# Inverse roots of the query and key rows on GpSimd instead of ScalarE and VectorE, in an encoder layer on one core

## The chip, the cores and the metric

One core of one Trainium2 chip runs the whole kernel. The metric is the device time of one launch in microseconds. Five engines with instruction queues of their own work side by side: TensorE (PE; its weight loads are PEld), VectorE (DVE), ScalarE (ACT), GpSimd (POOL) and SyncE (SP, which here only issues DMAs). Each engine runs its own queue strictly in the order in which the program was written; between engines there are only semaphores.

## The reference

One layer of a hybrid encoder, with the same weights on two groups of rows (256 and 512 tokens, together six tiles of 128 rows). After a normalisation and one wide projection, four heads of gated linear attention and four of differential attention run beside each other; their results are projected back and added, and a layer of 16 experts (each chooses its own rows) follows. What the change touches is the normalisation of the queries and keys of the differential heads:

```python
def rms_norm(x, gain):
    y = xf * lax.rsqrt(jnp.mean(xf * xf, axis=-1, keepdims=True) + RMS_EPS)
    return y * gain

q = q.reshape(B, T, DIFF_HEADS, 2, DIFF_DH)          # 8 maps of 64 channels a row
k = k.reshape(B, T, DIFF_HEADS, 2, DIFF_DH)
q = apply_rope(rms_norm(q, qn_g)) * (DIFF_DH ** -0.5)
k = apply_rope(rms_norm(k, kn_g))
```

Each row of 512 query channels, and each row of 512 key channels, so needs eight inverse roots of a mean of 64 squares.

## The kernel before

The program is written out by hand, one function for each engine, and that order is what runs. It has three stages: the projections with both attentions up to about 390 us, the choice of rows for the experts up to about 440 us, and the experts' weights, 384 tiles of 1 MB, up to the end.

The change lies in the loop over `BODY` = 24 steps. Step i works on head h = i // 6 of the linear attention and on row tile t = i % 6 of projection slice h + 2: on PE a unit of 24 products of 128x512 (a float32 product is made of three, lines 655 to 657). The slices of steps 0 to 5 and 12 to 17 hold the queries and keys of the differential heads; `rotary(i)` numbers their twelve row tiles v = 0 to 11. For such a tile each engine does, in its own place in the step:

- ACT squares the 512 columns out of PSUM (`squares`, L1131), DVE sums them to eight (`sum_squares`, L1558).
- ACT takes the logarithm and the exponential (`root_qk`, L1138 and L1139), and DVE refines the result with three instructions (`inverse_roots`, L1570 to L1572).
- ACT scales the eight maps of the row out of PSUM into `yr` (`rows_scaled`, L1147, eight instructions). POOL multiplies the swapped halves with the sine table (`swap_halves`, L544, two instructions), DVE multiplies with the cosine table (`cosine_half`, L1580) and adds both (`rope_add`, L1564), and PE transposes the sum (L702).

In the same steps the linear attention of the next head is prepared: ACT computes exponentials (L1168 to L1171), POOL does `last_minus` (L550), `state_factors` (L556) and `inter_queries` (L560), and DVE `query_factors` (L1518), `key_factors` (L1521), masks and carried sums (L1549). PE's scores of the next head (L725) wait for `key_factors`.

At the last tile of a slice (steps 5, 11 and 17, below a handover) the next slice's weights are split: ACT writes the high part into `wih` (`high_parts`, L1088, eight instructions), DVE the low part (`low_parts`, L1457, eight). There is one `wih` buffer, so ACT waits for the last product of the old slice, and PE waits for the first high and low part before it starts the new one.

Of the kernel before, what the change touches and what calls it, by code (L numbers as in the profile page):

```python
# [14 lines left out]
ACT = mybir.ActivationFunctionType  # L15
# [5 lines left out]
P = 128  # L21
# [6 lines left out]
HEADS = 4  # L28
# [112 lines left out]
def build(nc, a, y_prompt, y_sample, h2_prompt, h2_sample):  # L141
    ctx = ExitStack()
    with ctx:
# [13 lines left out]
        def at(name, off, shape, dt=F32):  # L157
# [75 lines left out]
        eps = at("eps", 224768, [P, 1])  # L233
# [45 lines left out]
        s_sq, s_sumq, s_rtq, s_inv, s_swap, s_t1, s_rope = (sem(n) for n in  # L279
            ("squares_qk", "sums_qk", "root_qk", "inverse_roots_qk", "swapped_half", "cosine_half", "roped"))  # L280
# [238 lines left out]
        def _(pool):  # L519
# [10 lines left out]
            pool.memset(eps[:], EPS).then_inc(s_eps, 1)  # L530
            ch.link(pool.memset(states[:], 0.0))
            pool.memset(Ssb[:], 0.0).then_inc(s_zero, 1)

# [32 lines left out]
            for i in range(BODY):  # L566
                h, t = i // NT + 1, i % NT
                if rotary(i) is not None:
                    swap_halves(rotary(i))
                if h < HEADS and t == 2:  # L570
                    last_minus(h)
                if h < HEADS and t == 3:
                    state_factors(h)
                if h < HEADS and t == 5:
                    inter_queries(h)

# [491 lines left out]
        def _(act):  # L1068
# [65 lines left out]
            def root_qk(v):  # L1134
                b8 = 8 * (v % 2)
                act.wait_ge(s_sumq, v + 1)
                out = st[:, 40 + b8:48 + b8]
                ch.link(act.activation(out, st[:, 24 + b8:32 + b8], ACT.Ln, scale=1.0 / DK, bias=eps[:, 0:1]))  # L1138
                act.activation(out, out, ACT.Exp, scale=-0.5).then_inc(s_rtq, 1)  # L1139

# [94 lines left out]
            for i in range(BODY):  # L1235
# [16 lines left out]
                if rotary(i) is not None:  # L1252
                    root_qk(rotary(i))
# [196 lines left out]
        def _(dve):  # L1450
# [104 lines left out]
            def sum_squares(v):  # L1555
                b8 = 8 * (v % 2)
                dve.wait_ge(s_sq, v + 1)
                dve.tensor_reduce(st[:, 24 + b8:32 + b8], yr[v % 2][:].rearrange("p (m c) -> p m c", m=8),  # L1558
# [6 lines left out]

            def inverse_roots(v):
                b8 = 8 * (v % 2)
                root, sums, work = st[:, 40 + b8:48 + b8], st[:, 24 + b8:32 + b8], st[:, 168 + b8:176 + b8]
                dve.wait_ge(s_rtq, v + 1)
                ch.link(dve.scalar_tensor_tensor(work, sums, DK * EPS, root, ALU.add, ALU.mult))  # L1570
                ch.link(dve.scalar_tensor_tensor(work, work, -0.5 / DK, root, ALU.mult, ALU.mult))
                dve.scalar_tensor_tensor(root, work, 1.5, root, ALU.add, ALU.mult).then_inc(s_inv, 1)  # L1572
# [429 lines left out]
```

## Time and profile before

| | us |
|---|---|
| three runs | 1530.59, 1531.45, 1532.46 |
| median | 1531.45 |
| span of the profiled execution, first to last instruction | 1529.8 |
| PE busy in it | 1501.1 |
| DVE, ACT, POOL busy | 1247.9, 1091.5, 169.4 |

The profiled execution has no time of its own beside its span; the span lies 0.8 us under the lowest run. All times of day below are us from the start of that span. A row of a timeline gives the start, the duration, the engine, the line, the operation, what it writes and reads, and in brackets how long the engine was idle before and what ended that.

### The profile page before, as it was taken

How to read it: one execution, taken by the hardware profiler on the slowest of the kernel's cores; microseconds unless marked ns; L12 is line 12 of the kernel's file. 1: busy time of each engine (PE TensorE's matmuls, PEld its weight loads, DVE VectorE, ACT ScalarE, POOL GpSimd, SP SyncE). 2: the span in 40 equal slices, each digit the busy share in tenths (PEclk: the TensorE clock that was granted, in tenths of full speed). 3: DMA queues.
4: the chain of work that ended last, by engine and by line, in shares of the span. 5: the costliest groups of instructions: out<-in, count | busy, mean ns of one | idle time of the engine just before them, and what ended most of it. 6: DMA issues, size and time to landing. Idle time of an engine off the chain costs nothing.

```text
span 1529.8 us, 18639 instructions
## 1 busy us (share of the span) xinstructions
PE 1501.1 (98%) x7271; PEld 1229.4 (80%) x7271; DVE 1247.9 (82%) x1151; ACT 1091.5 (71%) x1231; POOL 169.4 (11%) x123
## 2 busy tenths in 40 slices
PE   7999999999999999999999999999999999999997
PEld 7787777677878888888888888888888888888886
DVE  4348689775688898888989888888989888898985
ACT  7555456875357878787787878778787877778774
POOL 1013131000020201010110101011010101101010
PEclk9999999999899999999999999999999999999999
DMA  6111103202669999999999999999999999999993
GB/s 234 56 55 56 55 2 110 99 1 88 257 234 386 382 381 373 395 376 393 374 387 385 373 394 376 393 375 388 382 377 389 377 394 376 394 376 387 393 378 112
DMA packets 192246, 447.98 MB, mean 293 GB/s; under 512 B 13272, under 2 KB 13600, under 8 KB 192160
## 3 DMA queue, kind: packets, MB, share of 16 engines
q1 hardware_dynamic: 187776, 434.08, 76.3%
q0 software_dynamic: 4224, 12.65, 3.6%
q8 instruction: 58, 0.95, 0.3%
q14 instruction: 28, 0.23, 0.0%
q10 hardware_dynamic: 160, 0.07, 0.0%
HBM read 434.19 MB, written 12.58 MB: 292 GB/s over the span
## 4 chain that ended last, share of the span: by engine, by line
PE 90%; DVE 6%; ACT 2%; issue 1%; DMA 0%; POOL 0%; POOLq 0%; DVEq 0%; ACTq 0%
PE ps L992 23%; PE ps L994 23%; PE ps L993 23%; PE ps L655 5%; PE ps L656 4%; PE ps L657 4%; PE ps L1027 1%; DVE states L1549 1%; PE ps L881 1%; PE ps L913 1%; PE ps L972 1%; PE ps L985 1%; PE ps L926 1%; DVE slice_low L1457 1%; PE ps L897 1%
## 5 line engine op out<-in xcount | busy, mean ns | idle before, releaser
L1917 DVE TENSOR_TENSOR wl<-raw,wh 128x2048 fp32r<-128x2048 f32 x384 | 873.2, 2290 | 126.1 <-ACT wh L1397 124.4
L1397 ACT CAST wh<-raw 128x2048 fp32r<-128x2048 f32 x384 | 731.9, 1915 | 124.2 <-PE ps L994 122.8
L992 PE MATMUL ps<-wh,XTh 128*128 128x512 f32 x1024 | 404.9, 395 | 0.9 <-issue 0.9
L994 PE MATMUL ps<-wl,XTh 128*128 128x512 f32 x1024 | 399.5, 390 | 0.0
L993 PE MATMUL ps<-wh,XTl 128*128 128x512 f32 x1024 | 398.5, 389 | 0.0
L994 PEld LDWEIGHTS ps<-wl,XTh 128*128 128x128 f32 x1024 | 192.2, 188 | 41.2
L992 PEld LDWEIGHTS ps<-wh,XTh 128*128 128x128 f32 x1024 | 192.3, 188 | 38.9 <-issue 1.1
L993 PEld LDWEIGHTS ps<-wh,XTl 128*128 128x128 f32 x1024 | 192.5, 188 | 38.1
L992 PE MATMUL ps<-wh,gTh 128*128 128x512 f32 x512 | 200.9, 392 | 0.0
L994 PE MATMUL ps<-wl,gTh 128*128 128x512 f32 x512 | 199.5, 390 | 0.0
L993 PE MATMUL ps<-wh,gTl 128*128 128x512 f32 x512 | 199.2, 389 | 0.0
L599 POOL DMA_INDIRECT y_sample<-Ys,tabf x16 | 23.3, 1454 | 894.4 <-ACT Yp L1412 845.1
L994 PEld LDWEIGHTS ps<-wl,gTh 128*128 128x128 f32 x512 | 96.1, 188 | 20.3
L993 PEld LDWEIGHTS ps<-wh,gTl 128*128 128x128 f32 x512 | 96.2, 188 | 19.6
L992 PEld LDWEIGHTS ps<-wh,gTh 128*128 128x128 f32 x512 | 96.1, 188 | 19.4
L655 PE MATMUL ps<-wih,HTh 128*128 128x512 f32 x240 | 95.8, 399 | 3.3 <-DVE slice_low L1457 2.9
L657 PE MATMUL ps<-slice_low,HTh 128*128 128x512 f32 x240 | 93.7, 390 | 0.0
L656 PE MATMUL ps<-wih,HTl 128*128 128x512 f32 x240 | 93.6, 390 | 0.0
L1457 DVE SCALAR_TENSOR_TENSOR slice_low<-slice_raw,st,wih 128x512 fp32r<-128x512 f32 x48 | 34.6, 786 | 44.2 <-ACT wih L1088 44.2
L1417 ACT CAST gTh<-ps 128x384 fp32r<-128x384 f32 x64 | 30.8, 481 | 52.7 <-PE ps L1027 52.3
L1433 ACT ACTIVATE hid<-ps 96x512 f32<-96x512 f32 x64 | 38.2, 597 | 35.7 <-PE ps L994 35.7
L655 PEld LDWEIGHTS ps<-wih,HTh 128*128 128x128 f32 x240 | 45.0, 188 | 17.1 <-issue 5.2
(248 smaller groups left out, 1606.6 us busy)
## 6 DMA issues: line engine op xcount, KB each, us to landing
raw<-in_w_gate SPq DMA_DIRECT2D x128, 1024.0 KB, 11.2
raw<-in_w_up SPq DMA_DIRECT2D x128, 1024.0 KB, 11.5
raw<-in_w_down SPq DMA_DIRECT2D x128, 1024.0 KB, 12.0
slice_raw<-in_w_in SPq DMA_DIRECT2D x5, 2048.0 KB, 8.0
X<-in_x_sample SPq DMA_DIRECT2D x8, 512.0 KB, 6.9
slice_raw<-in_w_out SPq DMA_DIRECT2D x2, 2048.0 KB, 8.0
X<-in_x_prompt SPq DMA_DIRECT2D x4, 512.0 KB, 7.0
slice_raw<-in_w_in SPq DMA_DIRECT2D x4, 512.0 KB, 7.6
```

The source lines that it names most:

```text
L599: pool.indirect_dma_start(out=y_sample[0], out_offset=bass.IndirectOffsetOnAxis(ap=sidx[0:CAP_S, e:e + 1], axis=0), in_=Ys[e % 2][0:CAP_S, ...
L655: pe.matmul(out, lh, rh, start=(k == first), stop=False)
L656: pe.matmul(out, ll, rh, start=False, stop=False)
L657: return pe.matmul(out, lh, rl, start=False, stop=(k == last))
L992: pe.matmul(out, hi, rhs_h, start=first, stop=False)
L993: pe.matmul(out, lo, rhs_h, start=False, stop=False)
L994: return pe.matmul(out, hi, rhs_l, start=False, stop=last)
L1397: act.copy(wh[:, n % CONV, :], raw[:, n % RAW, :]).then_inc(s_wh, 1)
L1417: act.copy(gTh[act_buffer(q)][:, :, 0:CAP], ps[:, 6, 0:FC * CAP].rearrange("p (f c) -> p f c", f=FC)).then_inc(s_gth, 1)
L1433: act.activation(hid[0:CAP], ps[0:CAP, TILES[n - 1][1] % 2, :], ACT.Silu).then_inc(s_silu, 1)
L1457: dve.scalar_tensor_tensor(slice_low[n % 2][:, k, :], slice_raw[n % 2][:, k, :], gcol1[:, k:k + 1], wih[:, k, :].bitcast(F32), ALU.mult, A ...
L1917: dve.tensor_tensor(wl[:, n % CONV, :], raw[:, n % RAW, :], wh[:, n % CONV, :].bitcast(F32), ALU.subtract).then_inc(s_wl, 1)
```

## The change

The twelve pairs of ACT's logarithm and exponential and the twelve groups of three DVE refinements are gone. In their place POOL adds 64 * 1e-6 to the eight sums (L543 of the new text) and raises them to the power -0.5 (L545), with a wait of POOL on itself between the two. Since the root is now one of the sum and not of the mean, the rotary tables of the keys are multiplied by 8 on the host, and those of the queries lose their factor 1/8. DVE's sum of tile v now waits for POOL's power of tile v - 2, whose operand it overwrites.

```diff
-            pool.memset(eps[:], EPS).then_inc(s_eps, 1)
+            pool.memset(eps[:, 0:1], EPS).then_inc(s_eps, 1)
+            ch.mark(pool.memset(power, -0.5))
...
+            def inverse_roots(v):
+
+                b8 = 8 * (v % 2)
+                pool.wait_ge(s_sumq, v + 1)
+                if v >= 2:
+                    pool.wait_ge(s_free_q, v - 1)
+                out = st[:, 40 + b8:48 + b8]
+                pool.tensor_scalar(out, st[:, 24 + b8:32 + b8], DK * EPS, None, ALU.add).then_inc(s_meanq, 1)
+                pool.wait_ge(s_meanq, v + 1)
+                pool.tensor_tensor(out, out, power.broadcast_to([P, 8]), ALU.pow).then_inc(s_inv, 1)
...
                 if rotary(i) is not None:
-                    swap_halves(rotary(i))
-                if h < HEADS and t == 2:
+                    inverse_roots(rotary(i))
+                if h < HEADS and t == 3:
                     last_minus(h)
-                if h < HEADS and t == 3:
+                if h < HEADS and t == 4:
                     state_factors(h)
                 if h < HEADS and t == 5:
                     inter_queries(h)
+                if rotary(i) is not None:
+                    swap_halves(rotary(i))
...
-            def root_qk(v):
-                b8 = 8 * (v % 2)
-                act.wait_ge(s_sumq, v + 1)
-                out = st[:, 40 + b8:48 + b8]
-                ch.link(act.activation(out, st[:, 24 + b8:32 + b8], ACT.Ln, scale=1.0 / DK, bias=eps[:, 0:1]))
-                act.activation(out, out, ACT.Exp, scale=-0.5).then_inc(s_rtq, 1)
...
-                if rotary(i) is not None:
-                    root_qk(rotary(i))
...
             def sum_squares(v):
                 b8 = 8 * (v % 2)
                 dve.wait_ge(s_sq, v + 1)
+                if v >= 2:
+                    dve.wait_ge(s_inv, v - 1)
...
-            def inverse_roots(v):
-                b8 = 8 * (v % 2)
-                root, sums, work = st[:, 40 + b8:48 + b8], st[:, 24 + b8:32 + b8], st[:, 168 + b8:176 + b8]
-                dve.wait_ge(s_rtq, v + 1)
-                ch.link(dve.scalar_tensor_tensor(work, sums, DK * EPS, root, ALU.add, ALU.mult))
-                ch.link(dve.scalar_tensor_tensor(work, work, -0.5 / DK, root, ALU.mult, ALU.mult))
-                dve.scalar_tensor_tensor(root, work, 1.5, root, ALU.add, ALU.mult).then_inc(s_inv, 1)
...
-                if v is not None:
-                    inverse_roots(v)
...
-    sc = f(DK ** -0.5)
-    rot = np.stack([A * sc, B * sc, A, B], 1).reshape(P, -1)
+    back = f(DK ** 0.5)
+    rot = np.stack([A, B, A * back, B * back], 1).reshape(P, -1)
```

POOL's order is also changed: `swap_halves` goes from the head of a step to its end, and `last_minus` and `state_factors` are written one step later, which puts `last_minus` in the same place against the swaps as before and the other two in front of the swap that they followed. This is POOL's queue around tiles 3 to 5, the approach to the handover of step 5, before (`t_62` is the product with the sine table, `zT_90` the operand of `last_minus` and `state_factors`, `qhat` that of `inter_queries`):

```order
L544 TENSOR_TENSOR t_62<-yr_57,tabs 128x8x32 x2
L550 TENSOR_TENSOR zT_90<-blast,cum 128x768
L544 TENSOR_TENSOR t_62<-yr_58,tabs 128x8x32 x2
L556 TENSOR_TENSOR zT_90<-zT_90,K 128x768
L544 TENSOR_TENSOR t_62<-yr_57,tabs 128x8x32 x2
L544 TENSOR_TENSOR t_62<-yr_58,tabs 128x8x32 x2
L560 TENSOR_TENSOR qhat<-qhat,Q 128x768
```

And the same stretch of POOL's queue now (`st` holds sums and roots, `eps` the exponent beside the small constant):

```order
L557 TENSOR_TENSOR t_62<-yr_57,tabs 128x8x32 x2
L543 TENSOR_SCALAR st<-st 128x8
L545 TENSOR_TENSOR st<-st,eps 128x8
L563 TENSOR_TENSOR zT_90<-blast,cum 128x768
L557 TENSOR_TENSOR t_62<-yr_58,tabs 128x8x32 x2
L543 TENSOR_SCALAR st<-st 128x8
L545 TENSOR_TENSOR st<-st,eps 128x8
L569 TENSOR_TENSOR zT_90<-zT_90,K 128x768
L557 TENSOR_TENSOR t_62<-yr_57,tabs 128x8x32 x2
L543 TENSOR_SCALAR st<-st 128x8
L545 TENSOR_TENSOR st<-st,eps 128x8
L573 TENSOR_TENSOR qhat<-qhat,Q 128x768
L557 TENSOR_TENSOR t_62<-yr_58,tabs 128x8x32 x2
```

The pairs of tiles 3, 4 and 5 came in; `inter_queries` moved ahead of the swap of tile 5. On DVE the queue from tile 4's sum to the low parts of the next slice was:

```order
L1558 TENSOR_REDUCE st<-yr_57 128x8
L1518 TENSOR_TENSOR qtil<-qtil,Q 128x768
L1570 SCALAR_TENSOR_TENSOR st<-st 128x8
L1571 SCALAR_TENSOR_TENSOR st<-st 128x8
L1572 SCALAR_TENSOR_TENSOR st<-st 128x8
L1521 TENSOR_TENSOR zT_89<-zT_89,K 128x768
L1580 TENSOR_TENSOR t_0_59<-yr_58,tabs 128x512
L1564 TENSOR_TENSOR t_0_59<-t_0_59,t_62 128x512
L1457 SCALAR_TENSOR_TENSOR slice_low_56<-slice_raw_54,st,wih 128x512 x8
```

and is now:

```order
L1566 TENSOR_REDUCE st<-yr_57 128x8
L1524 TENSOR_TENSOR qtil<-qtil,Q 128x768
L1527 TENSOR_TENSOR zT_89<-zT_89,K 128x768
L1580 TENSOR_TENSOR t_0_59<-yr_58,tabs 128x512
L1572 TENSOR_TENSOR t_0_59<-t_0_59,t_62 128x512
L1463 SCALAR_TENSOR_TENSOR slice_low_56<-slice_raw_54,st,wih 128x512 x8
```

The three refinements between the query and the key factors are gone; nothing else moved there.

## Rows read from the trace of the kernel before

**Rows 1.** The page: the chain that ended last, by engine.

```profile
PE 90%; DVE 6%; ACT 2%; issue 1%; DMA 0%; POOL 0%; POOLq 0%; DVEq 0%; ACTq 0%
```

**Rows 2.** Waits of PE, 130 to 190 us: total, times, longest, in us.

```profile
PE ps L655 <- DVE slice_low L1457: 1.5, 2, 1.3
PE ps L725 <- DVE zT L1521: 0.5, 1, 0.5
PE ps L655 <- ACT wih L1088: 0.2, 1, 0.2
```

**Rows 3.** Timeline of PE, the handover of step 5.

```profile
137.75 1.61 PE L725 MATMUL ps<-qtil,zT 64*128 64x128 f32 x24 [0.54 <-DVE zT L1521]
140.66 0.47 PE L655 MATMUL ps<-wih,HTh 128*128 128x512 f32 x1 [1.30 <-DVE slice_low L1457]
```

**Rows 4.** Timeline of PE, the handover of step 11.

```profile
185.66 0.47 PE L655 MATMUL ps<-wih,HTh 128*128 128x512 f32 x1 [0.15 <-DVE slice_low L1457]
```

**Rows 5.** Timeline of ACT, the handovers of steps 5 and 11.

```profile
136.86 1.75 ACT L1147 ACTIVATE yr<-ps,st 128x64 f32<-128x64 f32 x8 [2.21 <-DVE st L1572]
138.45 5.04 ACT L1088 ACTIVATE wih<-slice_raw,st 128x512 fp32r<-128x512 f32 x8
...
184.01 5.02 ACT L1088 ACTIVATE wih<-slice_raw,st 128x512 fp32r<-128x512 f32 x8 [4.09 <-PE ps L657]
```

**Rows 6.** Timeline of DVE, the handover of step 5.

```profile
132.64 0.69 DVE L1558 TENSOR_REDUCE st<-yr 128x8 f32<-128x512 f32 x1 [0.21 <-ACT yr L1131]
...
134.10 0.71 DVE L1570 SCALAR_TENSOR_TENSOR st<-st 128x8 f32<-128x8 f32 x1
134.85 1.77 DVE L1571 SCALAR_TENSOR_TENSOR st<-st 128x8 f32<-128x8 f32 x1
136.66 0.17 DVE L1572 SCALAR_TENSOR_TENSOR st<-st 128x8 f32<-128x8 f32 x1
136.74 0.95 DVE L1521 TENSOR_TENSOR zT<-zT,K 128x768 f32<-128x768 f32 x1
```

**Rows 7.** Timeline of POOL, steps 3 and 4, and step 17.

```profile
132.57 2.22 POOL L544 TENSOR_TENSOR t<-yr,tabs 128x256 f32<-128x256 f32 x2 [1.49 <-DVE t L1564]
134.76 1.84 POOL L556 TENSOR_TENSOR zT<-zT,K 128x768 f32<-128x768 f32 x1
...
244.07 1.82 POOL L560 TENSOR_TENSOR qhat<-qhat,Q 128x768 f32<-128x768 f32 x1
```

**Rows 8.** Timeline of DVE, rope additions in steps 2 and 18.

```profile
121.42 0.69 DVE L1564 TENSOR_TENSOR t<-t,t 128x512 f32<-128x512 f32 x1
...
244.15 2.30 DVE L1564 TENSOR_TENSOR t<-t,t 128x512 f32<-128x512 f32 x1 [1.33 <-POOL t L544]
```

**Rows 9.** Timelines of DVE, ACT (two rows) and PE, tile 0, steps 0 and 1.

```profile
101.10 0.68 DVE L1558 TENSOR_REDUCE st<-yr 128x8 f32<-128x512 f32 x1
...
102.99 1.76 ACT L1147 ACTIVATE yr<-ps,st 128x64 f32<-128x64 f32 x8 [0.64 <-DVE st L1572]
104.58 0.92 ACT L1183 COPY khT<-ps 128x256 f32<-128x256 f32 x2
...
106.78 0.48 PE L750 MATMUL ps<-V,khT 64*128 64x128 f32 x2
```

**Rows 10.** Timeline of POOL: an issue behind its own memset, a swap, a small copy.

```profile
1.58 0.72 POOL L524 DMA_DIRECT2D wg<-in_gla_wg_f  x1 [0.32 <-POOL wg L522]
...
104.89 1.43 POOL L544 TENSOR_TENSOR t<-yr,tabs 128x256 f32<-128x256 f32 x2 [21.12 <-ACT yr L1147]
...
422.92 0.28 POOL L611 COPY tabf<-tabf 16x64 f32<-16x64 f32 x1 [0.19 <-issue]
```

**Rows 11.** The chain that ended last, in order of time: start, us, what.

```profile
271.58 1.13 PE ps L881 x4
```

**Rows 12.** Timeline of PE, the attention's first scores.

```profile
270.39 2.31 PE L881 MATMUL ps<-KT,QT 64*128 64x512 f32 x8
```

**Rows 13.** A window of core 0: engines' busy us, then PE's granted clock.

```profile
388.00:398.00 10.00, 10.00 (x39) 9.09 (x39) 4.58 (x10) 3.39 (x6) 0.00 (x0) 0.51 1.01 380
```

More of the change, by code:

```diff
@@ L232, in build @@
         decay = at("decay", 224704, [P, NCH])
-        eps = at("eps", 224768, [P, 1])
+        eps = at("eps", 224768, [P, 2])
+        power = eps[:, 1:2]
         Ys = [at(f"Ys{j}", 163840 + 4096 * j, [P, D]) for j in range(2)]
@@ L278, in build @@
         s_unit, s_free_a, s_free_q = sem("unit_in_psum"), sem("unit_copied_by_act"), sem("unit_scaled_by_act")
-        s_sq, s_sumq, s_rtq, s_inv, s_swap, s_t1, s_rope = (sem(n) for n in
-            ("squares_qk", "sums_qk", "root_qk", "inverse_roots_qk", "swapped_half", "cosine_half", "roped"))
+        s_sq, s_sumq, s_meanq, s_inv, s_swap, s_t1, s_rope = (sem(n) for n in
+            ("squares_qk", "sums_qk", "sums_guarded_qk", "inverse_roots_qk", "swapped_half", "cosine_half", "roped"))
         s_tab = sem("rotary_tables_ready")
```

## The prediction

> **What bounds the kernel now.** I read the page first: PE is busy for 1501.1 of 1529.8 us and holds 90% of the chain that ended last [rows 1]. So only what PE does not have to wait for any more can shorten the run, and the question is where PE waits and for whom. I then asked for PE's waits stretch by stretch over the loop in which the change lies. Before 130 us there is next to none; from 130 to 190 us there are 2.2 us, 1.5 + 0.5 + 0.2 [rows 2], and the stretch from 190 to 260 us shows nearly the same list once more. Both lists come from one place, the handover from a slice of queries or keys (steps 5 and 17).
>
> The timelines say who is late there. Behind the old slice's last product and a few transposes PE would be ready for the next head's scores at 137.75 - 0.54 = 137.21, waits 0.54 for DVE's key factors, and after the scores waits 1.30 for the first low part: the new slice begins at 140.66 [rows 3]. At the handover of step 11, where no rows are scaled, PE waits only 0.15 and starts 1.65 after ACT's first high part [rows 4, 5]. What is late at step 5 is ACT: it scales tile 4 from 136.86, because it waited 2.21 for DVE's last refinement, and starts the high parts only at 138.45 [rows 5]. DVE was late with that refinement for a reason of its own: two of the three instructions on 128x8, of which the third took 0.17, took 0.71 and 1.77 [rows 6], while POOL ran the swap of tile 3 and then the 768-wide multiply of 1.84 [rows 7]. The key factors stood behind them on DVE and started at 136.74.
>
> **What the removal gives.** Twelve times ACT loses two short instructions and DVE three, but nearly all of it lies beside PE's products and is worth nothing. It counts at the two handovers. The key factors can follow the query factors, about 2.6 us earlier (0.71 + 1.77 + 0.17), so the 0.54 goes. PE is then through with the scores at 137.21 + 1.61 = 138.8, and by the 1.65 of step 11 it finds its first parts ready if ACT starts them by 137.2; the old slice's last product, which ACT must wait for, lies before the transposes that PE ended by 137.21. Against 140.66 that is 1.8, plus the wait of 0.2 behind it: **2.0 us at each handover** at most, if the roots come in time.
>
> **What POOL's two instructions cost.** For an addition of eight columns the near rows are a copy of 64 columns at 0.28, and the multiplies: 256 columns take about 0.72 (half of 1.43) and 768 take 1.84 [rows 7, 10], so a column costs 2.2 ns and an instruction 0.16 without columns. I take 0.2. The wait of POOL on itself: the one row that has it shows 0.32 [rows 10]; I take 0.3. From the end of another engine's instruction to POOL's start 0.14 passes (ACT's maps end at 104.75, POOL's swap starts at 104.89) [rows 9, 10], and back about 0.05. **No row shows a power.** It cannot be below 0.16. Above, I bound it by the 768-wide multiply, 1.84, that is, a hundred times the work of a multiply for each column. [...] From the sum to the first scaled map this makes 0.14 + 0.2 + 0.3 + 0.6 + 0.05 = **1.3 us**, against 1.21 now (101.78 to 102.99) [rows 9]. So the new path is not shorter where nothing disturbs the old one; it is shorter where the old one is disturbed.
>
> At tile 4 the sum ends at 133.33 now [rows 6]. The roots are then ready at 134.6, the maps scaled 1.6 later at 136.2, before 137.2: covered. The cover is gone when the power takes over 1.6, and past that each further us is lost at the handover. But POOL's addition stands behind the swap of tile 3, which ended at 134.79 [rows 7], about as late as I assume the roots. That swap waits for DVE's addition of tile 2, which comes earlier now by about the 0.6 of refinements that DVE no longer does in step 3. And POOL's addition can be caught behind one of DVE's factor instructions, 0.95 [rows 6]. I charge 0.2 at each handover for this: 1.8 remains.
>
> **The moved steps.** `state_factors` now stands between the roots and the swap of tile 4. Its result is needed for the key transposes after the next unit, over 6 us later. It may fall on the cosine product and rope addition of tile 3 on DVE, but these now start by 135 at the latest, so even 1.84 of delay ends before 138, where the low part is due: nothing. `inter_queries` of step 17 stood behind the swap of tile 11 and held DVE's addition for 2.30 instead of 0.69 [rows 7, 8]; now it runs ahead of the swap, while ACT scales. That saves 1.6 on DVE, whose work holds the chain from there to the attention. PE feels little of it: of its eight score products there the first four start at 270.39 and the second four, which need ACT's exponentials, at 271.58, and four take up to 1.13, so PE itself waited 0.1 to 0.3 [rows 11, 12]. I count 0.2. The new wait of the sums for the power of tile v - 2 is always met, as that tile's maps were scaled long before.
>
> The contention itself is what the trace shows, 1.77 for 0.17 beside POOL's 1.84 [rows 6, 7]. [...]
>
> **The sum.** 2 x 1.8 + 0.2 = 3.8 us less. The span would go from 1529.8 to 1526.0, and the median of 1531.45 to **1527.6 us**. The rest of the run moves up unchanged, since the experts' stage is filled by PE and its DMAs follow DVE's releases.
>
> **The rivals.**
> First, the gain is there but small: the power takes 1.6 to 2.6, or POOL's lock eats it. At 2.1 each handover keeps 1.8 - 0.5 = 1.3, and tile 0 begins to hurt, as does tile 6: the state keys are copied by 105.50 and PE wants them at 106.78 [rows 9], so a path 1.28 longer than 1.21, a power of 1.8, is free and 2.1 costs 0.3. 2 x 1.0 = 2.0 less, 1529.4; at 2.6 nothing is left. For it: no row shows a power, and POOL is known here as the slow one. Against: eight columns.
>
> Second, slower: the power is a slow routine. Past 2.6 us the two losses together outweigh the 1.8. At 4 us: 1.8 - 2.4 - 2.2 = -2.8 at each of two places, 5.6 us more, 1537. At 10 us each tile would need 0.6 + 0.7 + 10.7 + 1.8 = 13.8 between ACT, DVE and POOL against PE's 5.5 for a unit, and twelve tiles would cost up to 100 us. The point from which it decides is 2.6.
>
> [...]
>
> **How the numbers follow.** A forecast of 3.1 to 4.6 us less has a chance of 0.5; the small gain, 0 to 3 us, 0.28; the slow power 0.12; a clock stretch that grows 0.06, one that goes 0.04. 0.2% is 3.1 us, about what a measurement of this kernel can tell from no change. So faster 0.54, same 0.29, slower 0.17. The range runs from the full 2 x 2.0 + 0.3 with a run's scatter of 1, 1526.2, up to 1532.6, a power of about 2.9; it leaves out the slow routine and most of the clock's cases.
>
> **What would show it.** In the trace after: the power's duration, and the time from the sum to the first scaled map of tile 0 (1.3); PE's wait for L1521's successor gone; the high parts of step 5 starting by 137.2; PE's wait for the low part at 0.2 or less; the rope addition of tile 11 at 0.69. The prediction is wrong if the power is above 1.6, if POOL's addition waits for a swap, or if the low parts start late though ACT is early.

## The result and the profile after

| | before | after |
|---|---|---|
| median of five runs, us | 1531.35 | 1538.76 |
| lowest and highest | 1530.16, 1532.46 | 1535.98, 1539.63 |
| span of the profiled execution | 1529.8 | 1534.2 |

The changed kernel is slower: the ratio is 1.0048, 95% interval 1.0037 to 1.0058, that is, 7.4 us. The prediction was 3.8 us less, and the time lies outside its range. PE still holds nearly all of the chain, but POOL is now on it, where there was 0% [rows 1]. The page of the changed kernel, the chain by engine:

```profile
PE 89%; DVE 4%; ACT 2%; POOL 2%; DMA 1%; issue 1%; POOLq 0%; DVEq 0%; ACTq 0%
```

PE's waits from 130 to 190 us (total, times, longest), and the timeline of PE at the handover of step 5, against [rows 2, 3]. L740 is the old L725, L670 the old L655, L1463 the low parts, L1527 the key factors:

```profile
PE ps L670 <- DVE slice_low L1463: 3.5, 3, 3.2
PE ps L740 <- DVE zT L1527: 0.7, 1, 0.7
```

```profile
137.11 1.61 PE L740 MATMUL ps<-qtil,zT 64*128 64x128 f32 x24 [0.70 <-DVE zT L1527]
141.89 0.47 PE L670 MATMUL ps<-wih,HTh 128*128 128x512 f32 x1 [3.17 <-DVE slice_low L1463]
```

Both waits that the change was to remove have grown, 0.54 to 0.70 and 1.30 to 3.17. PE stood 0.81 us ahead of the kernel before when it came to this handover, and 1.23 behind it when the new slice began (141.89 against 140.66): 2.04 lost. At step 17 it is 1.25 and 3.24, so 1.99 lost. (The 0.8 ahead arose in the first 20 us and is scatter: the kernels below come to this handover between 0.9 ahead and 0.2 behind, the one with two powers apart.)

The place to look is POOL. The instructions of L545, the power: shortest, median and longest in ns; and its place at tile 0, by the timelines of DVE (the sum), POOL (addition and power) and ACT (the maps), against [rows 9]:

```profile
L545 POOL TENSOR_TENSOR st<-st,eps x12: 1663/1906/2205, 101.5 to 242.1; 128x8 f32<-128x8 f32 x12
```

```profile
100.30 0.68 DVE L1566 TENSOR_REDUCE st<-yr 128x8 f32<-128x512 f32 x1
101.17 0.26 POOL L543 TENSOR_SCALAR st<-st 128x8 f32<-128x8 f32 x1 [18.20 <-DVE st L1566]
101.51 1.68 POOL L545 TENSOR_TENSOR st<-st,eps 128x8 f32<-128x8 f32 x1
103.22 1.75 ACT L1155 ACTIVATE yr<-ps,st 128x64 f32<-128x64 f32 x8 [3.19 <-POOL st L545]
```

From the sum's end (100.98) to the maps 2.24 us pass, where it was 1.21 and I had worked out 1.3. Without the power's 1.68 it is 0.56: the other terms of that path were counted 0.1 too high, the power at a third of what it takes.

The timelines of ACT, POOL and DVE from tile 3 to the handover, against [rows 5 to 7]:

```profile
125.06 0.64 ACT L1146 ACTIVATE yr<-ps 128x512 f32<-128x512 f32 x1
...
130.17 1.75 ACT L1155 ACTIVATE yr<-ps,st 128x64 f32<-128x64 f32 x8 [3.98 <-POOL st L545]
...
133.96 0.64 ACT L1146 ACTIVATE yr<-ps 128x512 f32<-128x512 f32 x1
...
138.61 1.74 ACT L1155 ACTIVATE yr<-ps,st 128x64 f32<-128x64 f32 x8 [2.77 <-POOL st L545]
140.19 5.04 ACT L1103 ACTIVATE wih<-slice_raw,st 128x512 fp32r<-128x512 f32 x8
```

```profile
126.82 1.56 POOL L543 TENSOR_SCALAR st<-st 128x8 f32<-128x8 f32 x1
128.47 1.66 POOL L545 TENSOR_TENSOR st<-st,eps 128x8 f32<-128x8 f32 x1
...
135.41 0.88 POOL L543 TENSOR_SCALAR st<-st 128x8 f32<-128x8 f32 x1 [1.26 <-DVE st L1566]
136.37 2.20 POOL L545 TENSOR_TENSOR st<-st,eps 128x8 f32<-128x8 f32 x1
```

```profile
126.46 1.90 DVE L1507 TENSOR_TENSOR_SCAN cum<-scanm,zT 64x768 f32<-64x768 f32 x1
...
134.63 0.69 DVE L1566 TENSOR_REDUCE st<-yr 128x8 f32<-128x512 f32 x1 [2.06 <-ACT yr L1146]
...
140.99 1.89 DVE L1463 SCALAR_TENSOR_TENSOR slice_low<-slice_raw,st,wih 128x512 fp32r<-128x512 f32 x2 [2.54 <-ACT wih L1103]
```

Read ACT's rows from the top (squares are L1146, maps L1155, high parts L1103; the exponentials stand between the maps at 130.17 and the squares at 133.96): tile 3 is squared at 125.06, its maps wait 3.98 for POOL, and only behind them ACT comes to the exponentials and the squares of tile 4, at 133.96. So tile 4's sum starts at 134.63, 2.0 later than in [rows 6], before its own power has cost anything. Then addition and power take 3.2, the maps start at 138.61 instead of 136.86, the high parts at 140.19 instead of 138.45.

My theory after this was: (A) the power's duration, handed on from tile to tile along ACT's queue. The rivals: (B) that DVE and POOL hold each other up, whatever the operation, and where the pair stands; (C) POOL's new order. (The expectations call B the lock, or the port. The runs show how long an instruction of one engine was held beside one of the other, and no port.)

One part of B can be read off this trace. These are DVE's rows beside the power of tile 4, which ran from 136.37 to 138.57:

```profile
136.10 0.95 DVE L1527 TENSOR_TENSOR zT<-zT,K 128x768 f32<-128x768 f32 x1
136.97 0.69 DVE L1580 TENSOR_TENSOR t<-yr,tabs 128x512 f32<-128x512 f32 x1
137.76 0.69 DVE L1572 TENSOR_TENSOR t<-t,t 128x512 f32<-128x512 f32 x1
```

All three read two operands and take no longer than elsewhere (0.95 and 0.69 in [rows 6, 8]), and it is the same beside all the ten powers that have DVE at work beside them (tiles 0 and 6 have not). The power did not hold DVE up. DVE held the power up a little: in the six places where a DVE instruction with two operands was under way at its start it took 2.14 to 2.21, in the other six 1.66 to 1.68.

### The profile page after: what moved, and what is told of

It reads as the page before. It is cut to its first block, busy times and chain, and to the rows that moved or that the text cites. A ratio compares the mean times of both kernels' runs of the same rounds, so it can differ in the third digit from the quotient of the medians.

```text
span 1534.2 us, 18624 instructions
## 1 busy us (share of the span) xinstructions
PE 1498.1 (98%) x7271; PEld 1226.3 (80%) x7271; DVE 1236.2 (81%) x1115; ACT 1083.7 (71%) x1207; POOL 194.6 (13%) x148
## 4 chain that ended last, share of the span: by engine, by line
PE 89%; DVE 4%; ACT 2%; POOL 2%; DMA 1%; issue 1%; POOLq 0%; DVEq 0%; ACTq 0%
PE ps L1007 23%; PE ps L1009 23%; PE ps L1008 23%; PE ps L670 5%; PE ps L671 4%; PE ps L672 4%; PE ps L1042 1%; POOL st L545 1%; PE ps L896 1%; DVE slice_low L1463 1%; PE ps L928 1%; ACT yr L1155 1%; DVE states L1555 1%; PE ps L1000 1%; DMA h_sample_rows<-hn 1%
## 5 line engine op out<-in xcount | busy, mean ns | idle before, releaser
L670 PE MATMUL ps<-wih,HTh 128*128 128x512 f32 x240 | 96.5, 402 | 7.1 <-DVE slice_low L1463 7.1
L1463 DVE SCALAR_TENSOR_TENSOR slice_low<-slice_raw,st,wih 128x512 fp32r<-128x512 f32 x48 | 33.6, 765 | 49.0 <-ACT wih L1103 49.0
L670 PEld LDWEIGHTS ps<-wih,HTh 128*128 128x128 f32 x240 | 45.4, 189 | 20.8 <-issue 9.0
```

Of the source, the lines that this page charges most:

```text
L670: pe.matmul(out, lh, rh, start=(k == first), stop=False)
L1463: dve.scalar_tensor_tensor(slice_low[n % 2][:, k, :], slice_raw[n % 2][:, k, :], gcol1[:, k:k + 1], wih[:, k, :].bitcast(F32), ALU.mult, A ...
```

## The experiments

All medians stand against runs of the kernel before on the same chip.

**The power as a multiply.** Only the operation changes; the roots are left out, so what is computed behind them is not the layer's.

```diff
-                pool.tensor_tensor(out, out, power.broadcast_to([P, 8]), ALU.pow).then_inc(s_inv, 1)
+                pool.tensor_tensor(out, out, power.broadcast_to([P, 8]), ALU.mult).then_inc(s_inv, 1)
```

> The changed kernel with a multiplication in place of the power, in the same instruction form, with the same waits (the roots are then not roots, so the numbers that follow are not the layer's). Theory A, the duration of the power (1.66 to 2.20 us in the trace after): the multiplication takes about 0.25, ACT's maps of tile 4 start by 135.5 instead of 138.6, PE's wait for the first low part of step 6 falls from 3.2 to 0.3 us or less, and the time falls to 1527 to 1529. Theory B, the lock between GpSimd's and VectorE's operands in SBUF and the place of the pair behind the swap, whatever the operation: the addition alone waits up to 1.3 us for VectorE, so most of the delay stays, and the time is 1533 or more.

Measured: 1527.33 against 1530.32, ratio 0.9972 (0.9963 to 0.9981). PE's wait at the handover, and the timelines of POOL (tile 3) and ACT (tile 4):

```profile
PE ps L670 <- DVE slice_low L1463: 0.4, 2, 0.2
```

```profile
126.62 0.20 POOL L545 TENSOR_TENSOR st<-st,eps 128x8 f32<-128x8 f32 x1
...
134.28 1.75 ACT L1155 ACTIVATE yr<-ps,st 128x64 f32<-128x64 f32 x8 [1.72 <-POOL st L545]
136.64 3.79 ACT L1103 ACTIVATE wih<-slice_raw,st 128x512 fp32r<-128x512 f32 x6 [0.62 <-PE ps L672]
```

With nothing changed but the operation, 11 us come back, and the high parts wait for PE's last product instead of holding it. Against the kernel before PE gains 1.88 at step 5 and 1.87 at step 17; the prediction had 1.8 for each. DVE is as much in the addition's way as in the changed kernel (1.56 at tile 3), and the multiply too takes 0.2 in some places and 0.68 to 0.76 in those where the power took 2.14 to 2.21: place for place the power costs 1.46 more. So what POOL waits for DVE, and the order, which both kernels share, are no large part of the loss, and the prediction's sum holds for an operation of 0.2 to 0.75 us. The two handovers account for 2 x 3.9 = 7.8 of the 11 us; the rest is taken up under the clock.

**The price of a power, by itself.** Behind its last rotary step POOL, idle there, does this:

```diff
+            for again in range(3):
+                for n in (1, 2, 4, 8, 16, 24, 40):
+                    for op in (ALU.pow, ALU.mult):
+                        ch.link(pool.tensor_tensor(ruler[:, 40:40 + n], ruler[:, 0:n], power.broadcast_to([P, n]), op))
```

> The changed kernel, in which GpSimd, when it is done with the rotary steps and has nothing to do, raises 1, 2, 4, 8, 16, 24 and 40 columns of 128 rows to the power -0.5 and multiplies the same columns, three times over. It measures the disputed cost by itself. The prediction took 0.6 for 8 columns by way of a copy of 64 columns at 0.28 and a multiply of 256 at 0.72. Theory A, the power costs by the column: about 0.2 us a column, so 1.7 at 8 and 8 at 40, and 0.3 to 0.4 at 1. Rival B, it costs a fixed start (a routine that is called) and little for each column: 1.5 or more at 1 column and not much over 2 at 40. The multiply: 0.15 to 0.3 at every size. The run's time is not what this is for; the 42 added instructions may hold VectorE here and there, up to 5 us more than the changed kernel.

POOL's timeline in the third round, four powers and the multiply of 8 columns; one execution, 1534.1:

```profile
291.54 0.55 POOL L597 TENSOR_TENSOR ruler<-ruler,eps 128x1 f32<-128x1 f32 x1
294.94 1.63 POOL L597 TENSOR_TENSOR ruler<-ruler,eps 128x8 f32<-128x8 f32 x1
296.66 0.20 POOL L597 TENSOR_TENSOR ruler<-ruler,eps 128x8 f32<-128x8 f32 x1
296.94 2.89 POOL L597 TENSOR_TENSOR ruler<-ruler,eps 128x16 f32<-128x16 f32 x1
304.74 6.74 POOL L597 TENSOR_TENSOR ruler<-ruler,eps 128x40 f32<-128x40 f32 x1
```

From 8 to 40 columns 5.11 us come on top, 0.16 a column, and 0.37 are left without columns (1.63 - 8 x 0.158, by the step from 8 to 16). The power costs by the column, some 70 times the 2.2 ns of a multiply [rows 7, 10], so eight columns are not few for it; 1.63 is what eight take here, beside 1.66 to 1.68 in the shorter six of the twelve powers of the changed kernel. The multiplies of [rows 7, 10] say nothing of the power. From the start of the power of 8 columns to the next start 1.72 passes, for a duration of 1.63.

**The power twice.** A second power of the same sums into a scratch place, chained ahead of the one that counts.

```diff
+                ch.link(pool.tensor_tensor(st[:, 168:176], out, power.broadcast_to([P, 8]), ALU.pow))
                 pool.tensor_tensor(out, out, power.broadcast_to([P, 8]), ALU.pow).then_inc(s_inv, 1)
```

> The changed kernel with the power taken twice, one after the other with a wait between (the first into scratch). Theory A: each tile's path is 1.7 to 2.2 us longer, tile 3 and tile 4 each pass it on, so the handovers of steps 5 and 17 cost 2 to 4 us more each, and the keys of tiles 0 and 6 come too late for the state updates by about 1 us each: 1546 to 1551. Theory B: the second power adds a lock but little delay: under 1542.

Measured: 1557.08 against 1530.32, ratio 1.0171 (1.0156 to 1.0187), 19 us over the changed kernel. Waits of PE, 120 to 190 us:

```profile
PE ps L671 <- DVE slice_low L1464: 3.6, 1, 3.6
PE ps L741 <- DVE zT L1528: 3.2, 1, 3.2
```

The scores now wait about as long as the slice. The second power costs more than the first, 19 us against 7.4; I had expected about half of this. The two handovers lose 6.3 and 9.2, where the changed kernel lost 2.0 at each, and PE's granted clock was at the lower of its levels, 0.50, for 27 us between 120 and 265 us (3.4 in the profile of the changed kernel). How the 19 us divide between waits and clock no run separates.

**Which tiles.** The multiply for some tiles of a slice alone, the power for the rest.

```diff
-                pool.tensor_tensor(out, out, power.broadcast_to([P, 8]), ALU.pow).then_inc(s_inv, 1)
+                pool.tensor_tensor(out, out, power.broadcast_to([P, 8]), ALU.mult if v in (4, 10) else ALU.pow).then_inc(s_inv, 1)
```

> The changed kernel with GpSimd's power replaced by a multiply for tiles 4 and 10 alone, the tiles whose maps ACT scales just ahead of the next slice's high parts (the roots of these tiles are then no roots, which changes nothing in what is computed when). In the changed kernel PE starts step 6 late by the sum of two delays: tile 3's power (1.66 for 0.2) held ACT and through it tile 4's sum, and tile 4's own power (2.20). Theory A, the two delays add up along ACT's queue: this run takes back the second alone, about 1.5 us at each of the handovers of steps 5 and 17 and some 3 us in all: about 1535.7, PE's wait for the low part at 3.2 - 1.5 = 1.7. Rival B, only tile 4's power counts, as tile 3's delay would have been absorbed: PE's wait falls by all 3 us and the time reaches the 1527.3 of the kernel in which all twelve are multiplies. Rival C, only tile 3's counts: no change from 1538.8.

> The changed kernel with the multiply for tiles 3 and 9 alone, the tiles one step earlier. Theory A: tile 4's squares and sum come about 1.5 us earlier, since ACT gets through tile 3's maps earlier, and all behind them too: each handover 1.3 to 1.7 us earlier, about 1535.7, together with the run for tiles 4 and 10 about the whole of what the multiply gives at all twelve. Rival B (the prediction's treatment of tile 4 as if its sum stood still): no change, 1538.8. If the clock at 236 us fell because of PE's 3.2 us wait, the half-clock stretch there is gone in both runs.

> The changed kernel with the multiply for tiles 2 and 8 alone. Theory A: tile 3's squares start 1.5 to 2.4 us earlier, but tiles 3 and 4 still have their own powers, so a handover comes 1.0 to 1.5 us earlier; 1535 to 1536. Rival: nothing at the handover, as ScalarE catches up before tile 4: 1538.

> The changed kernel with the multiply in place of the power for tiles 2, 3, 4 and 8, 9, 10. The powers of tiles 3 and of tile 4 alone gave back 1.06 and 1.28 us at a handover, all twelve gave 3.95. Theory A, the delay is handed from tile to tile along ScalarE's queue (in the changed kernel tile 3's squares start at 125.06, before at 122.34), from tile 2 on at least: with the three tiles ahead of the handover fast, tile 3's squares start by 123 and the new slice by 138.8 to 139.3, as in the kernel with twelve multiplies, 1527.5 to 1528.5. Rival, the delay that tile 3 finds comes from tiles 0 and 1 as well: 1 to 2 us of it stay, 1529 to 1532.

"Shift" is how much later than in the kernel before PE starts the first product of the new slice, less the same just ahead of the handover of step 5, both from the starts of the same products in two traces.

| multiply at tiles | ratio to before (95%) | shift, us | regained against the changed kernel, us |
|---|---|---|---|
| none (changed kernel) | 1.0048 (1.0037 to 1.0058) | +2.04 | |
| 2, 8 | 1.0029 (1.0020 to 1.0038) | +1.05 | 0.99 |
| 3, 9 | 1.0029 (1.0018 to 1.0039) | +0.98 | 1.06 |
| 4, 10 | 1.0021 (1.0011 to 1.0031) | +0.76 | 1.28 |
| 2 to 4, 8 to 10 | 0.9987 (0.9978 to 0.9996) | -1.13 | 3.17 |
| all twelve | 0.9972 (0.9963 to 0.9981) | -1.88 | 3.92 |

Waits of PE, 130 to 190 us, with the multiply at tiles 4 and 10, then at 3 and 9, then at 2 to 4 and 8 to 10:

```profile
PE ps L670 <- DVE slice_low L1463: 2.1, 2, 2.0
PE ps L740 <- DVE zT L1527: 0.6, 1, 0.6
```

```profile
PE ps L670 <- DVE slice_low L1463: 3.2, 3, 2.9
```

```profile
PE ps L670 <- DVE slice_low L1463: 1.4, 4, 0.8
```

The three single runs give 3.33 together, the joint one 3.17: three delays that add up. Neither "only tile 4 counts" nor "only tile 3 counts" stands. The 0.75 between the joint run and all twelve is left, by subtraction, for tiles 0 and 1. Of the 1.46 by which a power exceeds a multiply, 1.0 to 1.3 reaches the handover from each of tiles 2, 3 and 4, and some 0.4 from each of tiles 0 and 1: ACT catches up only a little from one tile to the next. The medians, 1535.21, 1535.57 and 1534.11 for the single runs and 1528.87 for the joint one, lie within 0.4 of the expected figures but for tile 4, which gave 1.6 more than expected.

**ACT's order, with the power and without it.** The maps of tiles 4 and 10 are written behind the next slice's high parts.

```diff
                 if turning:
                     high_parts(FIRST + h + 1)
+                    if rotary(i - 1) is not None:
+                        rows_scaled(i - 1)
...
-                if rotary(i) is not None:
+                if rotary(i) is not None and t != 4:
                     rows_scaled(i)
```

In the changed kernel:

> The changed kernel with ScalarE's maps of tile 4 (and 10) written behind the high parts of the next slice instead of ahead of them. If the lateness reaches TensorE through ScalarE's queue alone (theory A), the high parts start at about 137 with the power as slow as ever, TensorE's wait for the first low part falls from 3.2 to 0.2 us, and the time is 1528 to 1531, below the kernel before if the half-clock stretch behind step 17 goes too. If the power holds up the other engines by other ways too (theory B, the port), the low parts on VectorE start late though the high parts are early, and the time is 1533 or more.

Measured: 1533.25 against 1530.32, ratio 1.0020 (1.0011 to 1.0029). Rows of ACT, POOL, DVE and PE at the handover of step 5:

```profile
135.92 5.01 ACT L1103 ACTIVATE wih<-slice_raw,st 128x512 fp32r<-128x512 f32 x8 [0.18 <-PE ps L672]
...
138.45 2.25 POOL L569 TENSOR_TENSOR zT<-zT,K 128x768 f32<-128x768 f32 x1
...
138.27 7.92 DVE L1465 SCALAR_TENSOR_TENSOR slice_low<-slice_raw,st,wih 128x512 fp32r<-128x512 f32 x8
...
141.40 0.47 PE L670 MATMUL ps<-wih,HTh 128*128 128x512 f32 x1 [1.30 <-DVE slice_low L1465]
```

The high parts start 4.3 us earlier than in the changed kernel and the slice begins at 139.16, but the low parts then fall beside `state_factors` and, from 142.61, tile 4's swap, and take 7.92 for eight, so PE waits 1.30 at the second one. More than half of the loss is regained, but the time, 1533.25, misses the 1528 to 1531 of theory A and lies in the range of B, though the high parts came early as A said. So B has a share here, of another kind than I thought: it is not the power that holds DVE, but `state_factors`, a POOL operation of 768 columns that starts at 138.45 behind the power (134.76 in the kernel before).

In the kernel before, and there also with DVE's refinements of tiles 4 and 10 behind the key factors:

> The kernel before, with ACT's scaling of tiles 4 and 10 written behind the next slice's high parts. Theory A, ACT's order is what makes the handover late before as well: high parts from about 136 instead of 138.45. But DVE gets to its low parts only behind the rope addition that ended at 139.1, so PE's wait of 1.30 falls to 1.1 or so and the key factors' 0.54 stay: 0.2 to 0.5 us at each handover, about 1530.7. Rival: the DVE work that then falls beside ACT's later maps and GpSimd's swap slows the low parts, nothing gained or 1 us lost.

> The same, and with DVE's three refinements of tiles 4 and 10 written behind the key factors. The key factors then start at 134.1 instead of 136.74, PE's wait of 0.54 for them goes, the refinements keep their contention with GpSimd's multiply, and the low parts start at about 138.2 instead of 139.25: 1.0 to 1.3 us at each handover, 2 to 2.6 in all, 1528.8 to 1529.4. If the key factors themselves fall beside GpSimd's 1.84 and take 2.5, only 0.5 us at each handover is left.

Measured: 1528.23 against 1530.77, ratio 0.9981 (0.9972 to 0.9990), and 1527.99, ratio 0.9979 (0.9970 to 0.9988). Waits of PE from 130 to 190 us, then rows of ACT and DVE, of the first of the two:

```profile
PE ps L655 <- DVE slice_low L1459: 0.7, 2, 0.5
PE ps L725 <- DVE zT L1523: 0.5, 1, 0.5
```

```profile
136.21 5.01 ACT L1088 ACTIVATE wih<-slice_raw,st 128x512 fp32r<-128x512 f32 x8 [2.18 <-PE ps L657]
...
138.37 5.39 DVE L1459 SCALAR_TENSOR_TENSOR slice_low<-slice_raw,st,wih 128x512 fp32r<-128x512 f32 x8
```

This beats both kernels: the high parts no longer stand behind maps that wait for a root. More came than I expected, 0.8 at the start of the slice and 0.4 behind it, as POOL's swap of tile 4 now comes at the end of the low parts, at 142.91 (5.39 for eight; 6.38 in the kernel before, with that swap from 139.24). Moving the refinements adds nothing that can be measured; the wait for the key factors goes, and that for the low part is 1.2 again.

**Exponentials first.** The changed kernel with the maps moved as above and `factors(h + 1)`, the exponentials of the next head, written ahead of the maps of tiles 3 and 9.

```diff
+                if t == 3 and h + 1 < HEADS:
+                    factors(h + 1)
                 if rotary(i) is not None and t != 4:
                     rows_scaled(i)
...
-                if t == 3 and h + 1 < HEADS:
-                    factors(h + 1)
```

> The changed kernel, with ACT's scaling of tiles 4 and 10 written behind the high parts (as in the run before, which gave 1533.25) and the next head's exponentials written ahead of the scaling of tiles 3 and 9. Theory A, what ACT does in its queue behind a wait for a power is what comes late: the exponentials now run while the power of tile 3 runs, the key factors on VectorE come 1.5 us earlier, and PE's wait of 0.7 for them goes. The low parts do not move much, as they wait for the high parts (from 135.9). About 1 us less than 1533.25: 1531.5 to 1532.5. Rival: the exponentials need an input that comes no earlier, or tile 3's maps, now 2 us later, push tile 4's squares and sum: 1533 to 1535.

Measured: 1535.51 against 1530.37, ratio 1.0034 (1.0021 to 1.0048), some 2 us over the run with the maps moved alone (the intervals overlap), just above the rival's range. The exponentials waited 3.94 for an input that DVE has by 130.2, tile 3's maps started at 132.94 instead of 130.17, and PE waited 1.4 for the key factors.

**POOL's new order alone**, in the kernel before: the changed kernel's places for `last_minus`, `state_factors` and `inter_queries`.

```diff
-                if rotary(i) is not None:
-                    swap_halves(rotary(i))
-                if h < HEADS and t == 2:
+                if h < HEADS and t == 3:
                     last_minus(h)
-                if h < HEADS and t == 3:
+                if h < HEADS and t == 4:
                     state_factors(h)
                 if h < HEADS and t == 5:
                     inter_queries(h)
+                if rotary(i) is not None:
+                    swap_halves(rotary(i))
```

> The kernel before with only the order of GpSimd's queue changed as in the change (swap at the end of the step, the three others where the change has them). Theories A and B both say that only inter_queries ahead of the swap of tiles 5 and 11 moves: VectorE's rope addition of tile 11 falls from 2.30 to 0.69 us, and the time stays within 0.5 us of the kernel before. Theory C, the new order is what costs: 1534 or more.

Measured: 1532.45 against 1530.32, ratio 1.0014 (1.0005 to 1.0023), a small loss where I expected next to none. Rows of POOL, DVE and PE:

```profile
143.86 1.87 POOL L560 TENSOR_TENSOR qhat<-qhat,Q 128x768 f32<-128x768 f32 x1 [3.69 <-ACT qhat L1177]
...
138.32 7.96 DVE L1457 SCALAR_TENSOR_TENSOR slice_low<-slice_raw,st,wih 128x512 fp32r<-128x512 f32 x8 [0.15 <-ACT wih L1088]
...
146.43 0.47 PE L655 MATMUL ps<-wih,HTh 128*128 128x512 f32 x1 [1.16 <-DVE slice_low L1457]
```

Without the swap ahead of it `inter_queries` runs as soon as ACT has its operand, at 143.86, beside the low parts: eight take 7.96 instead of 6.38, and PE waits 1.16 once more. In the changed kernel the pair stands ahead of `inter_queries` and holds it until 150.44, past the low parts, so this loss isn't there. So this part of C is not in the 7.4 us, and what else moved in POOL's queue stands in the multiply's kernel too, which is faster than the kernel before.

**The clock behind the waits.** The handovers cost 4.0 us, the medians differ by 7.4. (The two profiled executions differ by only 4.4: that of the changed kernel was the fastest of its five, with a mean granted clock of 0.993 where the others have 0.988 or 0.989.) In the profiled execution PE's granted clock fell to the lower of its levels right behind the wait of step 17. A window of the changed kernel (PE, PEld, DVE, ACT and POOL busy, PE's granted clock, DMA share, GB/s):

```profile
236.10:239.50 3.40, 3.20 (x8) 2.55 (x9) 3.40 (x7) 3.40 (x6) 0.00 (x0) 0.50 0.06 22
```

To tell a cause from a neighbour, PE makes seven products inside the wait, into the bank that the new unit overwrites. They take 1.88 us and leave 1.37 of the wait.

```diff
+                    if (s, t) in ((FIRST + 1, 0), (FIRST + 3, ORDER[0])):
+                        for _ in range(7):
+                            pe.matmul(bank(b), HTh[:, 0, 0:P], HTh[:, 0, 0:SL], start=True, stop=True)
```

In a first kernel the condition was `s in (FIRST + 1, FIRST + 3) and t == 0`, which is never true for the slice of step 18, as it begins with tile 2; so one handover was filled and the other not.

> The changed kernel, in which PE makes seven products of 128x512 into the bank of the new unit, to be overwritten, while it waits for the first low part at the handovers of steps 5 and 17 (2.7 to 2.9 us of work inside a wait of 3.2). The new slice can start no earlier. Theory A: what the handovers lose is fixed by ScalarE and VectorE (about 4.3 us in the profiled execution), and the rest of the 7.4 us is half-clock stretches that follow PE's long waits, as the one at 236.1 did right behind the wait of step 17. With the wait filled that stretch is gone, and the median falls by 1 to 3 us, to 1536 or so, while the handover rows stay. Rival: the clock stretches have nothing to do with these waits: no change from the changed kernel run beside it. Rival: the filler ends after the low part is ready, 0 to 0.3 us lost at each handover.

> The changed kernel as it is, beside the filled one on the same chip. All theories: about 1538, 6 to 8 us over the kernel before. It shows in a second profile whether the half-clock stretch behind the wait of step 17 comes back.

> The changed kernel with seven products of 128x512 inside PE's wait for the first low part at the handover of step 5 and at that of step 17. (In the run before, the second filler did not stand in the kernel, since that slice begins with tile 2; its profile had no half-clock stretch behind the filled wait and one of 3.4 us at 237.4 behind the unfilled one.) Theory A, the half-clock stretches follow PE's long waits: none at about 142 and none at about 237, PE's offsets between 145 and 270 us only the handovers' own, +3.3 to +3.5 against the kernel before from one start, and the median 1 to 2 us under the unfilled kernel run beside it. Rival, chance: a stretch stands behind a filled wait as well, or the median stays the same, the stretches between 385 and 430 us making up for it.

> The changed kernel as it is, beside the filled one. 1537 to 1539; by theory A a half-clock stretch of 3.4 us behind at least one of the two waits of 3.2 us.

| | median | before beside it | ratio (95%) |
|---|---|---|---|
| step 5 filled | 1538.91 | 1531.33 | 1.0057 (1.0045 to 1.0070) |
| changed kernel, same chip | 1537.16 | 1531.33 | 1.0047 (1.0032 to 1.0061) |
| both filled | 1534.27 | 1531.15 | 1.0021 (1.0012 to 1.0030) |
| changed kernel, same chip | 1537.76 | 1531.15 | 1.0046 (1.0032 to 1.0059) |

Windows behind the two handovers, of the changed kernel (third execution), then with both waits filled:

```profile
142.90:146.30 3.40, 3.20 (x9) 2.48 (x9) 3.40 (x7) 3.40 (x7) 0.00 (x0) 0.50 0.11 39
238.40:241.80 3.40, 3.40 (x10) 2.66 (x9) 3.37 (x6) 3.40 (x7) 0.00 (x0) 0.51 0.02 5
```

```profile
141.90:145.30 3.40, 3.14 (x13) 2.28 (x14) 3.40 (x5) 3.40 (x7) 0.49 (x1) 1.00 0.36 131
235.20:238.60 3.40, 3.14 (x13) 2.27 (x14) 3.40 (x5) 3.40 (x7) 0.50 (x1) 1.00 0.38 142
```

The slices begin no earlier with the filler (141.95 against 141.89 in the profiled execution above), yet the run is 3.5 us shorter, more than the 1 to 2 expected. In three profiled executions of the changed kernel a half-clock stretch stood behind five of six waits of 3.2, and each of the five cost PE 1.2 to 1.5 us; behind the three filled waits there was none, and behind the unfilled one of the first filled kernel one, at 237.4. The other kernels fit in: with waits of 2.9 to 3.0 (multiply at tiles 3 and 9, and at 2 and 8) three of four were followed by such a stretch, with waits of 1.97 (tiles 4 and 10) one of two, and behind the waits of 1.2 to 1.4 in the kernel before and in those with the maps or the order moved there was none. So a wait of this length is mostly paid twice, once as waiting and once as clock.

Not all of the 3.5 us is accounted for by this: five of six, at 1.2 to 1.5, are about 2.3 us a run. The clock also falls between 385 and 440 us, there by another amount in each execution (10.2, 6.8 and 13.6 us at the lower level in the three profiles of the changed kernel, 10.2 with both waits filled, 17.0 in the kernel before), and no run separates this part. It may also be why the first of the two filled kernels was not faster in its median, which stays unexplained: its interval and that of the changed kernel beside it overlap, and its profile had a half-clock stretch of 10 us at 394.5.

## Why the prediction was wrong

- **The 0.6 for the power.** This is the term that failed. It was my estimate, and no run shows it: the power measured 1.66 to 2.21, about three times that, up to and beyond my upper bound of 1.84, and the cost was per column, 0.16 us. Only a multiply in its place, 0.20 to 0.76, lay about there. With a multiply in its place the sum came out as written: 1.88 and 1.87 for 2 x 1.8, 3.0 us in the median for 3.8.
- **"At tile 4 the sum ends at 133.33 now."** The second failure, of structure. I asked only whether tile 4's own path has cover, and let the power take up to 1.6 before the handover would lose anything. But ACT does the maps of tile 3 ahead of the squares of tile 4, and so on back to tile 0; what a tile loses the next one inherits. Three tiles' losses of 1.0, 1.1 and 1.3 add up at the handover, so the point from which the change loses was not 2.6 but lay between 0.75 and 1.7. By its duration this power belongs to the first rival, which had 2.0 us less for 2.1; the second rival, a slow power, had the outcome right and its threshold of 2.6 too high. Both were built on the same missing step.
- **The addition "can be caught".** Charged at 0.2; it took 0.24 to 0.26 in four places and 0.61 to 1.57 in the eight where a DVE instruction that reads two operands was under way at its start. Tile 3's 1.56 fell beside DVE's scan of 1.90 at 126.46, and ended with it (128.38 and 128.36). With the multiply this delay was still there, 1.56 too, and PE gained its full 1.88 and 1.87 all the same.
- **"POOL's lock", of the first rival.** The power did not hold DVE up as POOL's multiply of 1.84 had, beside which a refinement took 1.77 for 0.17 [rows 6, 7]. Beside all ten powers that DVE worked beside, its 512- and 768-column instructions with two operands took their usual 0.69 and 0.95. The low parts were late because the high parts were.
- **Key factors.** Their three refinements went, but instead of 2.6 they came only 0.64 earlier, 136.10 for 136.74, less than the 0.8 that PE itself was ahead: sum and query factors stood behind the late squares. PE waits 0.70.
- **The moved steps.** `state_factors` costs nothing at 138.55, as the low parts are late anyway; it costs once they are early, as the runs with ACT's order moved show. The section on the change says that it, too, came in front of the swap that it followed; it did not, the two fences there show it between the same swaps, and `inter_queries` alone moved. The rope addition of tile 11 does take 0.69 at 248.04; tile 10's takes 2.35 at 243.76 beside `inter_queries` in its place. The 0.2 for this is not to be found.
- **The clock.** The forecast gave 0.06 to a stretch that grows and 0.04 to one that goes. The one of 0.51 between 388 and 398 [rows 13] went: the kernel before has 10.2 us of half clock there, the changed one none in its profile; but PE then waits 3.0 for `afft` at 405.76, because DVE waits 4.87 for a DMA of normalised rows, and has a half-clock stretch of 3.4 behind it. Together these come to nothing: PE is 3.7 behind the kernel before when that is at 388.5, 0.5 ahead of it at 397.5 and 4.1 behind at 406.2. What I did not see is that a wait itself may be followed by half clock; that is about 2.3 of the 7.4 us.
- **The sum of it.** The two handovers lose 2.04 + 1.99 = 4.0, which the experiments trace to the power. The clock behind them is about 2.3 by the stretches seen, and 3.5 by the kernel with both waits filled (1537.76 - 1534.27). Together that is 6.3 to 7.5 against 7.4 in the medians; how much of the last 1.1 is clock in the later stage, and how much is scatter, stays open.

## What to carry to other kernels

Before an operation that no row shows is moved onto an engine, measure it alone at two sizes: here the cost per column decided, and the multiplies said nothing of it. Where a chain passes through one in-order queue again for every tile, do not judge the last tile by itself; add up what all tiles ahead hand on. And where a queue holds the work that PE waits for, look at what is written ahead of it: moving eight scalings behind the high parts gave 2.5 us to the kernel before, without touching the roots.

## What the hardware showed

- POOL's power of float32 costs 0.16 us a column of 128 rows and 0.37 besides: 0.55 for 1 column, 1.63 for 8, 6.74 for 40; a multiply of 8 columns costs 0.20.
- A 128x8 addition on POOL took 0.61 to 1.57 instead of 0.24 where a DVE instruction with two inputs was under way at its start; eight low parts took 7.9 to 8.0 beside a POOL operation of 768 columns and a swap, 6.38 beside a swap alone, and 5.39 where the swap came only at their end.
- The power did not slow DVE: beside ten powers of 1.66 to 2.21, DVE's instructions with two inputs took their usual 0.69 (512 columns) and 0.95 (768). Where a DVE instruction with two inputs was under way at the power's start, it was 0.5 longer.
- A PE wait of 3.2 us was followed by 3.4 us at half clock (granted 0.50) in five of six cases, each 1.2 to 1.5 us of lost work; filled with idle products it was not, in three of three, and the whole run was 3.5 us shorter with two such fillers, of which the stretches explain about 2.3.
